# Moving operand read in turn from the two halves of each 512-column weight block, fp32r decoder trunk on one core

**Trace summary.** One profiled execution on the slowest core, in us unless ns is written; L12 is line 12 of the kernel. 1 busy time (PEld: TensorE's weight loads), 2 busy tenths in 40 slices (PEclk: granted clock), 3 DMA queues, 4 the chain that ended last, 5 costly groups with the idle time before them and its releaser, 6 DMA issues.

```text
span 2186.4 us, 28617 instructions
## 1 busy us (share of the span) xinstructions
PE 2175.4 (99%) x9768; PEld 1806.6 (83%) x9768; DVE 1457.7 (67%) x1866; ACT 1116.7 (51%) x1411; POOL 49.0 (2%) x49
## 2 busy tenths in 40 slices
PE   9999999999999999999999999999999999999998
PEld 7888888888888888888888888888888888888887
DVE  6476767777777765556457777685767676775554
ACT  7544455555555544444445444455555555554443
POOL 0000110000000000000000000020000000000000
PEclk9999999999999999999999999999999999999999
DMA  8667777777777766667577878557777777786665
GB/s 284 231 192 210 210 212 222 212 219 214 222 213 224 212 207 201 202 203 212 195 214 204 219 210 218 167 191 211 213 219 218 216 217 217 221 235 206 201 200 164
DMA packets 292964, 462.34 MB, mean 211 GB/s; under 512 B 189937, under 2 KB 190081, under 8 KB 292369
## 3 DMA queue, kind: packets, MB, share of 16 engines
q1 hardware_dynamic: 281712, 454.35, 71.1%
q0 software_dynamic: 784, 4.79, 0.6%
q10 hardware_dynamic: 10384, 2.11, 0.5%
HBM read 418.14 MB, written 2.10 MB: 192 GB/s over the span
## 4 chain that ended last, share of the span: by engine, by line
PE 86%; ACT 0%; issue 0%; DVE 0%; ACTq 0%
PE acc L1600 27%; PE acc L1602 27%; PE acc L1601 27%; PE acc L1578 1%; PE acc L1579 1%; PE sc_ps L1788 0%; PE acc L1863 0%; PE acc L1699 0%; PE acc L1698 0%; PE acc L1697 0%; PE misc L1819 0%; PE sc_ps L1819 0%; PE acc L1864 0%; PE sc_ps L1782 0%; PE sc_ps L1781 0%
## 5 line engine op out<-in xcount | busy, mean ns | idle before, releaser
L1093 DVE TENSOR_TENSOR w_lo<-raw,w_hi 128x1024 fp32r<-128x1024 f32 x782 | 958.5, 1228 | 638.8 <-ACT w_hi L726 638.0
L726 ACT ACTIVATE w_hi<-raw 128x1024 fp32r<-128x1024 f32 x782 | 829.0, 1063 | 818.4 <-PE acc L1602 764.7
L1600 PE MATMUL acc<-w_hi,X 128*128 128x512 f32 x2200 | 858.6, 390 | 1.1 <-DVE X L1102 1.1
L1602 PE MATMUL acc<-w_lo,X 128*128 128x512 f32 x2200 | 856.2, 389 | 0.0
L1601 PE MATMUL acc<-w_hi,X 128*128 128x512 f32 x2200 | 855.9, 389 | 0.0
L1600 PEld LDWEIGHTS acc<-w_hi,X 128*128 128x128 f32 x2200 | 413.0, 188 | 86.5 <-DVE w_lo L1093 1.5
L1602 PEld LDWEIGHTS acc<-w_lo,X 128*128 128x128 f32 x2200 | 412.9, 188 | 86.2
L1601 PEld LDWEIGHTS acc<-w_hi,X 128*128 128x128 f32 x2200 | 413.0, 188 | 85.1
L1600 PE MATMUL acc<-w_hi,hid 128*128 128x512 f32 x688 | 267.6, 389 | 0.0
L1601 PE MATMUL acc<-w_hi,hid 128*128 128x512 f32 x688 | 267.6, 389 | 0.0
L1602 PE MATMUL acc<-w_lo,hid 128*128 128x512 f32 x688 | 267.6, 389 | 0.0
(11 more groups left out here) (208 smaller groups left out, 1137.1 us busy)
## 6 DMA issues: line engine op xcount, KB each, us to landing
raw<-w_stream SPq DMA_DIRECT2D x782, 512.0 KB, 4.0
f_turned_a<-hc SPq DMA_TRANSPOSE x136, 3.3
std_rinv<-tsum SPq DMA_TRANSPOSE x136, 3.7
h<-x_t SPq DMA_DIRECT2D x8, 256.0 KB, 6.1
out<-Z SPq DMA_DIRECT2D x4, 512.0 KB, 3.0
f_turned_a<-tsum SPq DMA_TRANSPOSE x88, 3.3
std_rinv<-hc SPq DMA_TRANSPOSE x88, 4.1
raw<-w_stream SPq DMA_DIRECT2D x4, 256.0 KB, 4.2
```

What stands on the lines that cost most here:

```text
L726: nc.scalar.activation(placed(w_hi, slot, exact(c, rounds)), raw[slot][:, :], ACT.Copy).then_inc(hi_ready, 1)
L1093: nc.vector.tensor_tensor(placed(w_lo, slot, at), raw[slot][:, :], placed(w_hi, slot, at), ALU.subtract)\
L1600: nc.tensor.matmul(bank, xh, hi, start=(kt == 0), stop=False)
L1602: op = nc.tensor.matmul(bank, xh, lo, start=False, stop=(kt == k_tiles - 1))
```

**Timings so far.**

| What | Value |
|---|---|
| Time, median of 3 runs | 2188.46 us (2187.22 to 2189.14) |
| Span of the profiled execution | 2186.4 us |
| TensorE matmul busy | 2175.4 us (99%), 9768 instructions |
| TensorE weight load busy | 1806.6 us (83%) |
| VectorE busy | 1457.7 us (67%) |
| ScalarE busy | 1116.7 us (51%) |
| DMA: HBM read | 418.14 MB, 192 GB/s over the span |
| Mean granted TensorE clock | 0.999 |

**Task.**

```python
def gmlp_chunk_mixer(h, w_in, ln_g, ln_b, w_s, b_s, w_out):
    z = jax.nn.gelu(h @ w_in)                      # 2048 x 4096
    ...
    return (u * mixed.reshape(B, S, GMLP_WIDTH)) @ w_out   # 2048 x 2048

def dilated_attention_mixer(h, w_qkv, w_o, cos, sin):
    qkv = (h @ w_qkv).reshape(B, S, 3, N_DIL, HEADS_PER_GROUP, HEAD_DIM)   # 2048 x 9216
    ...
    return o.reshape(B, S, ATTN_WIDTH).astype(h.dtype) @ w_o               # 1024 x 2048

def conv_ffn(h, w_gate, w_up, conv_w, conv_b, w_down):
    g = h @ w_gate                                 # 2048 x 5632
    ...
    return (jax.nn.silu(g) * (h @ w_up)) @ w_down  # 5632 x 2048
```

**Patch.** The host stores each block of 512 weight columns of a token-stationary product with its 256 even columns first and its 256 odd columns behind them. The kernel reads the block as moving operand through a pattern that takes one column from each half in turn, 1024 bytes apart in a partition, so the columns reach the array in their natural order and PSUM holds what it held. The stream's size, the splits into high and low parts (which go over a whole unit), the stationary operands and the waits stay as they are. The units of the attention's output product (`U_WO` to `U_F1`) are stored as before.

```diff
+def woven(ap):
+    return ap.rearrange("p (a b) -> p b a", a=2)
...
@@ token_unit
-                    hi, lo = placed(w_hi, slot, kind, COLS * j, COLS * (j + 1)), placed(w_lo, slot, kind, COLS * j, COLS * (j + 1))
+                    hi = woven(placed(w_hi, slot, kind, COLS * j, COLS * (j + 1)))
+                    lo = woven(placed(w_lo, slot, kind, COLS * j, COLS * (j + 1)))
...
@@ first_unit, and last_down's closing loop: the same two lines
...
@@ host
+def weave(units):
+    return units.reshape(-1, P, UC // COLS, COLS // 2, 2).swapaxes(3, 4).reshape(-1, P, UC)
...
-    return np.ascontiguousarray(tiles.reshape(UNITS, UT, P, P).transpose(0, 2, 1, 3)).reshape(UNITS, P, UC)
+    units = np.ascontiguousarray(tiles.reshape(UNITS, UT, P, P).transpose(0, 2, 1, 3)).reshape(UNITS, P, UC)
+    return np.concatenate([weave(units[:U_WO]), units[U_WO:U_F1], weave(units[U_F1:])])
```

More of the change, by code:

```diff
@@ L1607, in first_unit @@
                 for j in range(2):
-                    hi, lo = placed(w_hi, u, u, COLS * j, COLS * (j + 1)), placed(w_lo, u, u, COLS * j, COLS * (j + 1))
+                    hi = woven(placed(w_hi, u, u, COLS * j, COLS * (j + 1)))
+                    lo = woven(placed(w_lo, u, u, COLS * j, COLS * (j + 1)))
                     halves = [(acc[u][:, t, :], X[:, j, P * t:P * (t + 1)], X[:, j, S + P * t:S + P * (t + 1)])
@@ L1693, in last_down @@
                             kt = 2 * n + j
-                            hi, lo = placed(w_hi, slot, u, COLS * j, COLS * (j + 1)), placed(w_lo, slot, u, COLS * j, COLS * (j + 1))
+                            hi = woven(placed(w_hi, slot, u, COLS * j, COLS * (j + 1)))
+                            lo = woven(placed(w_lo, slot, u, COLS * j, COLS * (j + 1)))
                             bank = acc[c % 2][:, t, :]
```

**Forecast.** TensorE was taken to bound the kernel, 9,216 matmuls at a 226.7 ns pitch making 2089 us of the span. The change's effect summed to 0, so the time would stay at 2188 us, range 2110 to 2240.

**Effect.** New time over old: 0.9559, so faster.

The changed kernel takes 2091.53 us (median of 4 runs, 2090.02 to 2093.49) against 2188.22 us before (median of 4 runs, 2187.22 to 2189.14): a ratio of 0.9559, 95% interval [0.9545, 0.9573]. It is 4.4% faster, 97 us, and falls out of the predicted range at its lower end.

A forecast was written before the change was run, and what follows sets the result against it.

The forecast's parts named there:

- What bounds the kernel: Whole kernel: TensorE, busy 2175.4 of 2186.4 us; only the pitch of about 9,216 changed matmuls, 2089 us, can move the end.
- The step that failed: Changed matmuls on TensorE: the 13.3 ns over the columns' 213.3 should not depend on the order in which columns are read.
- goes with the instruction: Pitch excess of TensorE matmuls: 13.3 ns at 512 columns, 11.7 at 256, so counted per instruction, hardly per column.
- the term that was put at 0: Changed matmuls on TensorE: effect of the new column order on their 226.7 ns pitch, forecast as 0.
- The rival on the faster side: TensorE: moving reads clash with weight load's reads, alternating halves could remove it; at most 123 us, 2065 us; some gain 0.2.
- The rival on the slower side: Moving operand's reads: alternation makes each column cost two cycles, 1963 us more, about 4150 us; with milder forms, chance 0.38.

**Why the time fell 4.4% where none was forecast.**

**The main cause.** A matmul of 512 columns that reads its moving operand contiguously started its follower after 226.7 ns; the same matmul reading one column from each of two places in turn does so after 215.9. The columns alone are 213.3 ns at the granted clock of 1.00, the 2.4 GHz level (matmuls of 128 and of 512 columns read in turn differ by 0.417 ns a column). 10.8 ns times 9,216 matmuls are 99.5 us, and 97 us were measured. It is the order of reading: with only the products of the high weights reading in turn, these had 215 and 216 ns and their contiguous neighbours 231, in the same stage and under the same weight loads; and with the weights stored as before and only read in turn the pitch was 216 as well.

**What bounds the kernel: right.** TensorE's pitch was said to be all that can move the end, with VectorE and ScalarE off the path; it is, before and after (99% busy both times, 86 and 85% of the chain).

**The step that failed.** The forecast saw that 13.3 ns of each pitch are not columns, and that 256 columns carry nearly as much, and concluded that an excess that "goes with the instruction" can't depend on the order of its columns. The first half held: 384 contiguous columns had 13.3 ns over theirs as well. The conclusion did not follow, and with it the term that was put at 0 was 99.5 us. The price per matmul is that of contiguous reading: 13.3 ns contiguous, 2.6 ns in turn.

**The rival on the faster side** was a clash of the moving reads with the weight load's reads, worth at most 123 us. In size it was near, 97 of 123 us. In mechanism it is not shown for this change. The two reads do hinder each other: the kernel before has both operands 32 bytes past a multiple of 256; with the moving operand left there and only the load moved by 8, 16 or 32 bytes the contiguous pitch rose from 226.7 to 231 and 233; with both at 64 or both at 96 bytes it was 226.7 again; moving the operand alone gave 229 to 237. Reading in turn stayed at 215.8 to 216.7 where the operand alone was moved. But no pair of places tried took a stage of contiguous reading below the 226.7 of the kernel before, so this address part, up to 10 ns, was not what the change took from it. What it took, 10.8 ns at the best place tried, did not shrink when two of three loads shrank from 128 tokens to 8 (226.7 in long stretches, about 233 in others) or to 1 (229.2). What in the contiguous stream makes these 10.8 ns stays open; that a shorter load does not lower them speaks against a count of the load's reads. No run does without weight loads, so a cost of any load at all beneath contiguous reading is not ruled out.

The Trainium skill, "SBUF — State Buffer", section "Who interferes with whom", gives TensorE two independent read ports, one for the moving operand and one for the weight load. The pitches above change when only the load's address changes (226.7 to 233.3 ns for 32 bytes), so the two are not independent in time here.

**The rival on the slower side**, two cycles a column where neighbours don't follow each other, came true for other orders and not for this one. Every second column took 453 ns, twice the contiguous 226.7 and near that price; two columns from each half in turn 328 to 340, four quarters in turn 283, four columns from each half 250. One column each from two places took 216 at distances of 16, 64, 256 and 1024 bytes alike. The forecast gave 0.38 to slower and said itself that no row shows such a matmul; the price varies from none to double between orders that look alike.

The Trainium skill, "SBUF — State Buffer", section "Door 1: The DMA port swizzle", states that an access which goes to a new 16-byte line pays and that two hits on a line absorb it. This case differs both ways: with halves in turn every column is in another line than the one before, at 216 ns, and every second column, two in each line, takes 453.

**What to carry to other kernels.**

When TensorE is the chain and idles for nothing, compare its start-to-start pitch with columns over clock, and ask of what is left over whether it depends on the operands' order and place, not only whether it is per instruction or per column; a fixed price can still be the price of an access pattern. For fp32r moving operands of this kind, one column in turn from two places is worth trying wherever the host can lay the data out (neighbouring 16-byte pieces did as well as halves 1024 bytes apart), but measure that very pattern, since its near relatives cost up to double. If the operand must stay contiguous, where it stands against the stationary operand was worth up to 10 ns a matmul here (226.7 to 236.7).

**What was not expected of the hardware.**

- The contiguous pitch mostly takes set values rather than a spread: whole stages stood at 226.7, 228.9, 233.3 or 236.7 ns for hundreds of matmuls on end, each by the places of the two operands.
- It can change with nothing moved: with the load at 48 and the moving operand at 32 bytes it was 233.3 ns for most of one stage, and 226.7 for about 10 us of it between two insertions of other matmuls; with loads of 8 tokens, stretches of 226.7 and of about 233 followed each other in the same way. This suggests that the phase of the two streams counts beside the addresses; no run varies it alone.
- Smaller or scattered loads made no stage of contiguous reading faster, and most of them slower: 231 to 236 ns with 96 tokens, about 230 with 32 and 64, 233.3 with every second token, 235.0 with every fourth.
